# Value units of 256 by 512 in runs of four token tiles, token halves of x, and a new order of gate rows and rate-1 queries

### What does this kernel compute?

```python
def ab_project(x, w_in, b_gate, pos):            # layer 0; D_MODEL 1024, SEQ 1024, float32
    z = x @ w_in                                    # one projection: mLSTM q, k, v, o and gates, then q, k, v of three dilated groups
    cuts = [W_A, 2 * W_A, 3 * W_A, 4 * W_A, 4 * W_A + 2 * H_A,
            4 * W_A + 2 * H_A + N_DIL * W_B, 4 * W_A + 2 * H_A + 2 * N_DIL * W_B]
    qa, ka, va, oa, gates, qb, kb, vb = jnp.split(z, cuts, axis=-1)      # W_A = W_B = 512, H_A = 4
    ...
    gates = (gates + b_gate).astype(jnp.float32)
    logi = gates[..., :H_A]
    logf = jax.nn.log_sigmoid(gates[..., H_A:])
    ...
# reference(): for each of the two layers, for a prompt (1 x 1024 tokens) and a sample group (8 x 8 tokens)
if layer % 2 == 0:
    qa, ka, va, oa, logi, logf, qb, kb, vb = ab_project(xp, w_in_ab[j], b_gate_ab[j], pos_p)
    h_a, (c_new, n_new, m_new) = mlstm_prompt(qa, ka, va, logi, logf)
    for g in range(N_DIL):                          # rates 1, 4, 16; 8 heads of 64
        o, l = dilated_prompt(qb[:, :, g], kb[:, :, g], vb[:, :, g], DIL_RATES[g], DIL_WINDOWS[g] // DIL_RATES[g])
    ...
    mix_p = ab_output(h_a, oa, outs, lses, w_out_ab[j])
...                                                 # layer 1: sliding-window attention with sinks; after every mixer and
...                                                 # every squared-ReLU MLP: x <- LayerNorm(ALPHA * x + sublayer(x))
```

### What does the change do?

Each value unit now holds 256 rows by 512 columns. x tiles stay stationary, 512 weight columns move, and each token tile has a PSUM bank of its own; mk, mv and v2 are done in two runs of four tiles, each of which goes through the whole weight matrix, so that each of these kinds takes eight units where it took four. v1 is one run of six tiles (banks 1 to 6) and v0 one run of three (banks 4 to 6), four units each. The sample tokens are multiplied in the last run of a kind. All eight blocks of x come in token halves, first halves ahead of second halves, with three whole weight units between them; the first unit comes in halves of 512 columns instead of 256 and 768. `WARM` goes from 37 to 19 (each makes the two passes that the trace counts). The gate rows are worked on in six pieces, spread over more units. The regrouped copy of x for rate 16 has four half buffers instead of two whole ones. The four query units q0 of rate 1 stand among the four value units v0 of rate 1, two of them side by side, where before the queries of each group were dealt out one ahead of each value unit; the q1 units all use bank 0.

```diff
@@ -53,8 +53,7 @@
 HIST = (0, 1, 2, 5, 6, 7)
 MAIN = (3, 4)
 HALVES = ((0, 520), (520, TOK))
-HALVED = 3
-WARM = 37
+WARM = 19
 ALL_TILES = tuple(range(8))
 V_TILES = (("near", 3, 4),
            (("class4", 0, 0), ("class4", 0, 1), 3, 4, ("class4", 1, 0), ("class4", 1, 1)),
@@ -166,16 +165,17 @@
 def units():
     u = []
     for m in ("mk", "mv"):
-        for half in range(2):
-            u += [(m, half, 0), (m, half, 1)]
-            u += [("mq", half + 2 * (m == "mv"), 0)]
+        for run in range(2):
+            u += [(m, run, p) for p in range(4)]
+            u += [("mq", run + 2 * (m == "mv"), 0)]
     u += [("mo", j, 0) for j in range(4)]
     u += [("k2", j, 0) for j in range(4)]
     u += [("k1", j, 0) for j in range(4)] + [("k0", j, 0) for j in range(4)]
-    qs = [(f"q{g}", j, 0) for g in (2, 1, 0) for j in range(4)]
-    for g in (2, 1, 0):
-        for half in range(2):
-            u += [qs.pop(0), (f"v{g}", half, 0), qs.pop(0), (f"v{g}", half, 1)]
+    for j in range(4):
+        u += [("q2", j, 0)] + [("v2", j // 2, 2 * (j % 2) + p) for p in range(2)]
+    for j in range(4):
+        u += [("q1", j, 0), ("v1", 0, j)]
+    u += [("q0", 0, 0), ("v0", 0, 0), ("q0", 1, 0), ("v0", 0, 1), ("q0", 2, 0), ("q0", 3, 0), ("v0", 0, 2), ("v0", 0, 3)]
     u += [("o", j, 0) for j in range(8)]
     u += [("up0", f, 0) for f in range(FF // P)]
...
@@ -191,13 +191,14 @@
 NU = len(UNITS)
 U_OUT = AT["o", 0, 0]
 V_KINDS = ("mk", "mv", "v2", "v1", "v0")
+RUNS = {"mk": 2, "mv": 2, "v2": 2, "v1": 1, "v0": 1}
 W_COLS = {"mq": 0, "mk": WA, "mv": 2 * WA, "mo": 3 * WA}
 QB0 = 4 * WA + 2 * HA
 for _g in range(NG):
     W_COLS[f"q{_g}"] = QB0 + _g * WB
     W_COLS[f"k{_g}"] = QB0 + (NG + _g) * WB
     W_COLS[f"v{_g}"] = QB0 + (2 * NG + _g) * WB
-ALL_SPLIT = KT + 2
+ALL_SPLIT = 2 * KT + 1
 RAW0, HL0 = 2, 2
 RAW_EXT, HL_EXT = 6, 2
...
@@ -260,12 +256,12 @@
 
 
 AFTER = {
-    ("mk", 0, 1): ["gate"], ("mq", 0, 0): ["rows1"], ("mk", 1, 0): ["rows2"], ("mk", 1, 1): ["s_mk", "rows3"],
-    ("mv", 0, 1): ["cols"], ("mq", 2, 0): ["kt"], ("mv", 1, 1): ["s_mv"], ("mq", 3, 0): ["hist", ("head", 0)],
+    ("mk", 0, 3): ["gate"], ("mk", 1, 0): ["forget"], ("mk", 1, 1): ["invalid"], ("mk", 1, 2): ["masked"], ("mk", 1, 3): ["s_mk"],
+    ("mq", 1, 0): ["sums"], ("mv", 0, 0): ["running"], ("mv", 0, 1): ["perms"], ("mv", 0, 3): ["cols"], ("mq", 2, 0): ["kt"], ("mv", 1, 3): ["s_mv"], ("mq", 3, 0): ["hist", ("head", 0)],
     ("mo", 1, 0): [("tail", 0), ("head", 1)], ("mo", 3, 0): [("back", 0), ("tail", 1), ("head", 2)],
     ("k2", 0, 0): [("back", 1), ("tail", 2), ("head", 3)], ("k2", 1, 0): [("back", 2), ("tail", 3)],
     ("k2", 2, 0): [("back", 3), "state"],
-    ("v2", 1, 1): ["s_v2"], ("v1", 1, 1): ["s_v1"], ("q0", 3, 0): ["first_scores"], ("v0", 1, 1): ["s_v0", "attention"],
+    ("v2", 1, 3): ["s_v2"], ("v1", 0, 3): ["s_v1"], ("v0", 0, 2): ["first_scores"], ("v0", 0, 3): ["s_v0", "attention"],
     ("o", 1, 0): [("shift", 0)], ("dn0", 1, 0): [("shift", 1)], ("co", 1, 0): [("shift", 2)], ("dn1", 1, 0): [("shift", 3)],
     ("o", 7, 0): [("norm", 0)], ("dn0", 7, 3): [("norm", 1)],
...
@@ -329,7 +325,7 @@
 
 def v_banks(kind):
 
-    return {"v0": range(5, 7), "v1": range(3, 6)}.get(kind, range(3, 7))
+    return {"v0": range(4, 7), "v1": range(1, 7)}.get(kind, range(3, 7))
 
 
...
@@ -339,14 +335,14 @@
             kind, j, p = UNITS[s]
             if kind in V_KINDS:
                 if p == 0:
-                    if j == 0:
+                    if j == RUNS[kind] - 1:
                         yield (kind, "samples"), "B7", (7,)
                     for b in v_banks(kind):
                         yield (kind, j, b), f"V{b}", (b,)
             elif not (kind.startswith("dn") and p):
                 for c in range(len(chunks(kind))):
-                    if UNITS[s] == ("q0", 3, 0):
-                        b = 4
+                    if kind == "q1":
+                        b = 0
                     elif s < U_OUT:
                         b = turn % 3
                         turn += 1
@@ -544,7 +540,7 @@
             + in_turn(("mk", [P, 8, WA], F32), ("mv", [P, 8, HA, DA + 1], F32), ("kST", [P, HA, TD], F32),
                       ("vS", [TD, HA, DA + 1], F32), at=11968),
             [("wt", 9616, [P, HA, 2, MW], F32)],
-            [("x_far", 16064, [P, 2, 2, SEQ], F32R)],
+            [("x_far", 16064, [P, 4, 2, SEQ // 2], F32R)],
             in_turn(("a", [P, 2, KT, MW], F32R), ("y", [P, KT, MW], F32), ("g_hi", [P, KT, MW + 2], F32R),
                     ("st", [P, 4, MW], F32), ("relu", [P, 2, MW], F32), ("relu2", [P, 2, MW], F32),
                     *((f"w_raw{RAW0 + i}", [P, UW], F32) for i in range(RAW_EXT)),
...
@@ -623,7 +618,7 @@
 
         parts_before = [0]
         for kind, j, p in UNITS:
-            quiet = (kind.startswith("dn") and p < 3) or (kind in V_KINDS and not (j == 1 and p == 1))
+            quiet = (kind.startswith("dn") or kind in V_KINDS) and p < 3 and (kind, j) != ("v2", 0)
             parts_before.append(parts_before[-1] + quiet)
 
         def used_up(u):
@@ -631,8 +626,10 @@
             kind, j, p = UNITS[u]
             if parts_before[u + 1] > parts_before[u]:
                 return part_done, parts_before[u + 1]
+            if (kind, j) == ("v2", 0) and p < 3:
+                return far_used, 2 * p + 2
             if kind in V_KINDS:
-                return ps.full((kind, "samples"))
+                return ps.full((kind, "samples") if j == RUNS[kind] - 1 else (kind, j, v_banks(kind)[-1]))
             return ps.full((kind, j, len(chunks(kind)) - 1))
 
...
@@ -720,27 +717,26 @@
 
         def far_step(u, k):
 
-            return 4 * (2 * UNITS[u][1] + UNITS[u][2]) + k
-
-        def far_steps(u):
-
-            n = far_step(u, 4)
+            return KT * UNITS[u][1] + 2 * UNITS[u][2] + k
+
+        def far_steps(u, k):
+
+            if UNITS[u] in (("k1", 2, 0), ("k1", 3, 0)):
+                return [2 * (UNITS[u][1] - 2) + k]
+            n = far_step(u, 4 + k)
             return [n] if UNITS[u][0] == "v2" and n < 2 * KT else []
 
-        LATER_HALF = {("q2", j, 0): (4 * j + 2, 4 * j + 3) for j in range(4)}
-        NEXT_HALF = {("k1", 2, 0): (0,), ("k1", 3, 0): (1,), ("v2", 0, 0): (5,), ("v2", 0, 1): (9,), ("v2", 1, 0): (13,)}
-
         def far_left(n):
 
             return ps.full(("v2", n // KT, 6)) if n % KT == KT - 1 else (far_used, n + 1 - n // KT)
 
         def by_class(x, n):
 
-            return pattern(x[:, n % KT, BASE[0]:TOK], [BASE[1], 2], [1, 4], [4, P])
+            return pattern(x[:, n % KT, BASE[n // KT]:TOK], [1, 4], [4, P])
 
         def far_rows(n, part):
 
-            return x_far[:, n % 2, part, :].rearrange("p (t c i) -> p t c i", t=2, c=4)
+            return x_far[:, n % 4, part, :].rearrange("p (c i) -> p c i", c=4)
 
         def in_time(row, t, lo, hi):
 
@@ -842,15 +838,19 @@
                         sp.wait_ge(kv_stored, 16 * KV_STORES)
                     sp.dma_start(raw[raw_slot(u)][:, :], a["w"][u]).then_inc(raw_in[raw_slot(u)], 16)
 
-                sp.dma_start(raw[0][:, 0:256], a["w"][0, :, 0:256]).then_inc(first_in[0], 16)
-                for k in range(KT):
-                    for i, (lo, hi) in enumerate(HALVES if k < HALVED else ((0, TOK),)):
-                        done = half_in[k] if k < HALVED and i == 0 else x_in[k]
-                        sp.dma_start(x_raw[:, k, lo:hi], a["x"][:, k, lo:hi]).then_inc(done, 16)
-                    if k == 0:
-                        sp.dma_start(raw[0][:, 256:UW], a["w"][0, :, 256:UW]).then_inc(first_in[1], 16)
-                    if k == 3:
-                        load(1)
+                def load_x(i, ks):
+
+                    lo, hi = HALVES[i]
+                    for k in ks:
+                        sp.dma_start(x_raw[:, k, lo:hi], a["x"][:, k, lo:hi]).then_inc(x_late[k // 2] if i else x_in[k], 16)
+
+                for i in range(2):
+                    sp.dma_start(raw[0][:, 512 * i:512 * i + 512], a["w"][0, :, 512 * i:512 * i + 512]).then_inc(first_in[i], 16)
+                    load_x(0, (i,))
+                for u in (1, 2, 3):
+                    load(u)
+                    load_x(0, (2 * u, 2 * u + 1))
+                load_x(1, range(KT))
                 copies = []
                 for g in range(NG):
                     kept = KEEP_S[g] - TD
@@ -860,7 +860,7 @@
                         copies.append((o[f"cache{g}"][c * n:(c + 1) * n, :], a[f"cache{g}"][rows, :]))
                 copies.append((o["cache3"], a["cache3"][TD:P, :]))
                 n_copies = len(copies)
-                for u in range(2, NU):
+                for u in range(4, NU):
                     load(u)
                     if u >= 5 and copies:
...
@@ -963,6 +963,7 @@
 
                     begin("gate")
                     pe.wait_ge(gate_in, 16)
+                    pe.wait_ge(xlo, ALL_SPLIT)
                     for k in range(KT):
```

(207 more changed lines are left out.)

36 lines of the change are left out of this document (10 added, 26 removed).

### What does the profiler show before the change?

How to read it: one execution, slowest core, us unless ns; L and a number is a source line. 1 busy time by engine, 2 the same in 40 slices (tenths; PEclk the granted TensorE clock), 3 DMA queues, 4 the chain that set the end, 5 groups by cost and what they waited for, 6 DMA issues and landing times.

```text
span 865.7 us, 17469 instructions; the slowest of 8 cores (860.9 to 865.7 us)
## 1 busy us (share of the span) xinstructions
PE 849.1 (98%) x7208; PEld 817.4 (94%) x7208; DVE 481.5 (56%) x985; ACT 366.2 (42%) x723; POOL 136.7 (16%) x180
## 2 busy tenths in 40 slices
PE   9999999999999999999999999999999999999995
PEld 9999998899999999998779899999999879999995
DVE  4256114676576555346786898885666473433223
ACT  4422324211245762233664687784443263443001
POOL 1100400123331002011504300000122332000011
PEclk9999999999999999999999999999999999999998
DMA  8375527211232213235926755556465955888820
GB/s 265 112 188 146 143 73 156 60 36 50 74 93 77 76 49 111 86 100 179 257 89 186 239 180 184 174 174 214 139 206 169 295 175 158 267 287 279 280 95 26
DMA packets 35679, 132.97 MB, mean 154 GB/s; under 512 B 4500, under 2 KB 5668, under 8 KB 34992
## 3 DMA queue, kind: packets, MB, share of 16 engines
q1 hardware_dynamic: 32624, 119.54, 45.1%
q0 software_dynamic: 2704, 12.18, 5.1%
q10 hardware_dynamic: 272, 0.14, 0.1%
HBM read 128.89 MB, written 9.77 MB: 160 GB/s over the span
## 4 chain that ended last, share of the span: by engine, by line
PE 93%; DVE 3%; DMA 2%; ACT 1%; issue 1%; SPq 0%; DVEq 0%; POOL 0%; ACTq 0%; POOLq 0%
PE ps L955 17%; PE ps L915 14%; PE ps L916 13%; PE ps L917 13%; PE ps L1001 7%; PE ps L1002 7%; PE ps L1003 7%; DMA w_raw<-in_w 2%; PE ps L1214 2%; PE ps L1349 1%; PE ps L1019 1%; PE ps L1018 1%; PE ps L1055 1%; PE ps L1180 1%; PE ps L1075 1%
## 5 line engine op out<-in xcount | busy, mean ns | idle before, releaser
L1951 DVE TENSOR_TENSOR w_lo<-w_raw,w_hi 128x1024 fp32r<-128x1024 f32 x123 | 163.4, 1335 | 116.0 <-ACT w_hi L1385 114.9
L1385 ACT CAST w_hi<-w_raw 128x1024 fp32r<-128x1024 f32 x123 | 128.7, 1050 | 160.4 <-PE ps L917 81.4
L1001 PE MATMUL ps<-w_hi,x_hi 128*128 128x256 f32 x400 | 112.8, 282 | 0.0
L1002 PE MATMUL ps<-w_lo,x_hi 128*128 128x256 f32 x400 | 112.6, 281 | 0.0
L1003 PE MATMUL ps<-w_hi,x_lo 128*128 128x256 f32 x400 | 112.4, 281 | 0.0
L915 PE MATMUL ps<-x_hi,w_hi 128*128 128x264 f32 (+3 forms) x352 | 109.5, 311 | 0.5 <-DVE w_lo L1951 0.5
L916 PE MATMUL ps<-x_lo,w_hi 128*128 128x264 f32 (+3 forms) x352 | 108.7, 309 | 0.0
L917 PE MATMUL ps<-x_hi,w_lo 128*128 128x264 f32 (+3 forms) x352 | 108.6, 308 | 0.0
L1001 PEld LDWEIGHTS ps<-w_hi,x_hi 128*128 128x128 f32 x400 | 76.0, 190 | 0.8 <-issue 0.7
L1003 PEld LDWEIGHTS ps<-w_hi,x_lo 128*128 128x128 f32 x400 | 76.0, 190 | 0.0
L1002 PEld LDWEIGHTS ps<-w_lo,x_hi 128*128 128x128 f32 x400 | 75.9, 190 | 0.0
(11 more groups left out here) (417 smaller groups left out, 1883.4 us busy)
## 6 DMA issues: line engine op xcount, KB each, us to landing
w_raw<-in_w SPq DMA_DIRECT2D x165, 512.0 KB, 4.5
w_hi_plain<-in_w SPq DMA_DIRECT2D x20, 512.0 KB, 5.3
w_lo_plain<-in_w SPq DMA_DIRECT2D x20, 512.0 KB, 5.5
out_cache<-in_cache SPq DMA_DIRECT2D x8, 512.0 KB, 6.8
x_raw<-in_x SPq DMA_DIRECT2D x5, 516.0 KB, 13.1
vc<-in_vc POOLq DMA_DIRECT2D x1, 2304.0 KB, 15.2
out_cache<-in_cache SPq DMA_DIRECT2D x3, 672.0 KB, 7.5
kc<-in_kc POOLq DMA_DIRECT2D x1, 1728.0 KB, 10.3
```

Of the source, the lines that this page charges most:

```text
L1001: pe.matmul(out, xh, wh[:, k, :], start=kt == 0 and i % 2 == 0, stop=False, skip_group_check=True)
L1002: pe.matmul(out, xh, wl[:, k, :], start=False, stop=False, skip_group_check=True)
L1385: act.copy(w_hi[part_slot(v)][:, :], raw[raw_slot(v)][:, :]).then_inc(whi, 1)
L1951: dve.tensor_tensor(w_lo[s][:, :], raw[raw_slot(v)][:, :], w_hi[s][:, :].bitcast(F32), ALU.subtract).then_inc(wlo, 1)
```

### What were the times without the change?

| | |
|---|---|
| time, median of 3 runs | 870.55 us (867.07 to 976.17) |
| time of the profiled execution | 867.49 us |
| its span, slowest core (all cores) | 865.7 us (860.9 to 865.7) |
| PE busy | 849.1 us, 98% of the span, 7,208 matmuls |
| PEld (weight load) busy | 817.4 us, 94% |
| DVE, ACT, POOL busy | 481.5, 366.2, 136.7 us |
| chain of waits that ended last | PE 93%, DVE 3%, DMA 2%, ACT 1%, issue 1% |
| HBM read, written | 128.89 MB, 9.77 MB (160 GB/s over the span) |
| mean granted clock, all cores | 0.994 to 0.998 |

### What was predicted before the run?

TensorE, busy for 98% of the span, was taken as the bound. From 868.8 us, 4.4 us for the earlier start and 1.5 us for products came off, 1 us for waits was added: 863.9 us; range 858 to 871 us.

### Did it help?

New time over old: 1.0052, so slower.

| | before | after |
|---|---|---|
| time, median of 10 runs each | 869.72 us | 873.47 us |
| ratio | | 1.0052, 95% interval 1.0036 to 1.0069 |
| span of the profiled execution, slowest core (all cores) | 865.7 us (860.9 to 865.7) | 869.6 us (861.1 to 869.6) |
| matmuls | 7,208 | 6,300 |
| mean of the cores' starts of the gate rows' products | 36.0 us | 40.4 us |

The account below looks back on a forecast made before the run.

Parts of the forecast that it names:

- should then keep pace: After the earlier first product, halves of x and three weight units arrive in time, each pair of row blocks feeding 5.6 us.
- The earlier start: At the kernel's start, 19 warm-ups instead of 37 let the first product start at about 6.8 us, 4.4 us earlier.
- The saving on products: In the value units, 872 matmuls of 512 columns replace 1,744 of 256, at 233 against 235 ns: 1.5 us saved.
- The waits for weights: Twelve more units in mk, mv and v2 leave raw buffers little slack at the start; 1 us allowed for waits.
- the way to the other side: Late weights and row operations on VectorE stall each of sixteen mk and mv units about 0.8 us: 13 us, time 877 us.

### Why was the prediction wrong?

The forecast was 864 us, about 5 us shorter than before; the change made the kernel about 4 us longer (873.47 against 869.72 us, 1.0052 times the time before). All ratios below are times divided by that of the kernel before on the same chip.

**The main cause is a wait that nobody needed there.** The prediction said that, after an earlier first product, the halves of x and the weights "should then keep pace". That step failed, and not for want of bandwidth. ScalarE and VectorE wait once for two small constants (`ident` and `vecs`) ahead of their loop over the units. Before, all of x was split ahead of that wait. The change moved the splitting of row blocks 4 to 7 of x into the loop, behind it. GpSimd issues the constants only once a piece of x has landed (15.4 us), and they then land behind the rest of x: at 24.9 us on the profiled core, where ScalarE had stood idle for 11.5 us and TensorE stood idle for 7.9 us (5.0 to 8.8 us over the eight cores). With only this wait moved behind the splitting of x, TensorE's idle time went, and the gate rows' products, which need all of x, started at 31.3 us on the mean instead of 40.4. The ratio fell from 1.0052 to 1.0016, and the mean span of the eight cores from 866.4 to 861.7 us, under the 863.4 us of the kernel before. With the copies from cache to cache issued later in both, the same edit took the ratio from 1.0042 to 0.9922, 1.2% or about 10 us. That is more than the 0.5% by which the change was slower.

**The pause cost the clock as well.** The granted clock fell during the pause, and it stood at 0.50, the lower of the two levels (1.2 GHz), for the 4.1 us after it; ten products took 4.34 us instead of 2.33. The Trainium skill, page "TensorE: Matmul & The Clock Gate", section "What's actually happening", says that the throttled state is the default and that activity releases it. The trace agrees: a granted clock of 1.00 in the 8 us before the pause, 0.50 after it, 0.97 in the next 4 us. The prediction had no term for it.

**The earlier start was sized about right.** The prediction put the first product at 6.8 us; it came at 7.36 us, 3.8 us earlier than before. The kernel before with nothing but the shorter warm-up became 0.35% shorter (0.9965, 3.0 us), since about 1 us of the 4 is given back in waits for x.

**The saving on products was mis-sized.** The prediction set two products of 256 columns against one of 512 at 235 and 233 ns, on steps taken from two kinds of unit, and made it 1.5 us. With each value product of 512 columns done as two of 256 in the kernel with only that wait moved, it became 0.58% or 5.0 us longer. The steps show where: 119.9 ns before against 227.8 ns after in the rate-16 value units (12 ns a pair, 192 pairs, 2.3 us), 119.7 against 232.3 ns on the mean of the rate-4 ones (7 ns, 144 pairs, 1.0 us), and 118.1 ns against 231.7 ns in mv (4.5 ns a pair; if mk is as mv, 384 pairs, 1.7 us). That is 5.0 us without the rate-1 units. The straight line through 256 and 392 columns had mixed products with x stationary and products with weights stationary, and a difference of 2 ns a pair was less than such a line can carry. The Trainium skill, same page, section "Back-to-back issue gap", gives N / 2.4 + 2.5 ns for an isolated matmul at the full clock, 215.8 ns at 512 columns, and says that in a stream the weight loads share in setting the spacing. By its 2.5 ns for each product saved, 872 fewer would be an estimate of 2.2 us. The runs show 228 to 232 ns at 512 columns and 5.0 us, and they decide.

**The waits for weights were the right worry, but they were hidden.** The prediction allowed 1 us, and named late weights as the way to the other side, at 13 us. In the changed kernel they were 0 to 1.8 us between 50 and 80 us, besides a new wait of 1.2 us on every core, behind the two rate-1 query units that stand side by side. Weights issued between 42 and 60 us took 11.7 to 13.2 us to land there too, so it seems that they were slow but early enough for a TensorE that came late. With the wait for the constants moved alone, TensorE was 9 us earlier in the stretch where each 5.6 us unit asks for 512 KB beside the cache copies (6.9 MB in all) and the tables. Weights took 12.8 us to land on the slowest core, 4 to 7 of a core's splits between 36 and 80 us waited for a landing instead of 1 to 4, the waits of TensorE grew to 1.6 to 5.6 us, unevenly over the cores, and the ratio fell only to 1.0016. With the copies issued behind later units as well, a weight landed in 3.5 us on one core, these waits went, and the ratio was 0.9922. With the copies moved alone it was 1.0042, so the copies were not what made the change slower.

**The sum, on the means of the eight cores.** In the profiled executions, up to the gate rows' products the changed kernel is 4.4 us later, from there to the end 1.5 us shorter (827.2 against 825.7 us), 2.9 us in all. Two sets of sample products, 1.9 us, moved from the first part into the second. Without them the start lost 6.3 us and the rest gained 3.4 us. The 5.0 us of products, less the 1.2 us wait and 0.3 us of waits for weights, would be 3.5. An eighth of the value products stand in the first part, so this agrees only within the 2.7 us to which the 5.0 is known.

What stays open: how much of the time the slow clock alone cost, as 40 products of ones put in to fill the pause ran only behind it; whether the ratio of 0.9922 would be the same on the chip of the other runs; and what later cache copies would do to the kernel before, which was not run, though it had 0.2 us of these waits at most.

### What carries over to other kernels?

When a change moves work from a straight prologue into a loop, list every wait that stood between the two and ask which the moved work now inherits. One wait for a small table can cost more than all that the change was meant to win, and a constant that is loaded behind bulk data lands with the bulk data (here 8.7 us for 42 KB). And where a pause is removed early in a kernel, look at the next stretch that is short of bandwidth: what the pause hid comes out there, and the gain shows only once both are dealt with.

### What did the runs show of the hardware?

In most value units a product of 512 columns cost 227 to 233 ns and two of 256 cost 236 to 240 ns, and the difference depended on the unit (4.5 ns a pair in mv, 12 ns in the rate-16 units), although the columns are the same in number. Weight loads were 88% of the span in the changed kernel and 94% before; that they are the reason was not tested. A 42 KB table took 8.7 us from issue to landing behind x, longer than the 5.0 us of a 512 KB weight unit in the same first 45 us.
